# Moving matmul operands in SBUF: tiles 320 bytes later, and operands of h laid 256 columns apart instead of 272

### Which function is being tuned?

```python
# first block, two layers
h = rms_norm(x, norm_g[l]);  proj = h @ w_in[l]
y_pool, y_attn = ...                       # both times silu of a slice of proj
mkv = rms_norm(mem, mem_norm_g[l]) @ w_mem_kv[l];  y_mem = ...
merged = g0 * (y_pool @ w_branch[l, 0]) + g1 * (y_attn @ w_branch[l, 1]) + g2 * (y_mem @ w_branch[l, 2])
x = x + merged @ w_out[l]
# second block
h = rmsnorm(h_res, norm1_w);  proj = h @ w_in           # q, k, v, z, gates, short convolution
o_dn = gated_deltanet_bidir(...)
merged = sigmoid(gate_a) * (o_dn @ w_branch_dn) + sigmoid(gate_b) * (y_b_in @ w_branch_sc)
h_res = h_res + merged @ w_out
h2 = rmsnorm(h_res, norm2_w);  gu = h2 @ w_gate_up
h_res = h_res + (silu(gu[..., :D_FF]) * gu[..., D_FF:]) @ w_down
out = rmsnorm(h_res, final_norm_w)[:, N_META:]
```

### What was edited?

A tile `home_shift` of 80 columns (320 bytes in each partition) is put ahead of the tiles of scope `one`, so that all of the first block's own tiles lie 320 bytes later; those of scope `two` and the common ones stay. The operands of the two layers (normed input and merged branches), of the second output projection and of gate/up still lie in the memory of h_hi and h_lo, but now from column 80 of the flat tile with 256 columns for each k row, instead of from column 16 with 272. The units of the second block (hB, and the 272-column views) read h_hi and h_lo as before. The uses of hS in the other places are renamed in the same way as those shown (`hS_hi[l]`, `hW_hi`, `hG_hi`).

```diff
@@ -72,6 +72,7 @@
     FILL["y", _level] = (8 + 4 * _level, 9 + 4 * _level)
 DN_SCALE = P ** -0.5
 UNITS = 8
+LAYER0_AT, LAYER1_AT, OUT_AT, GATE_UP_AT = 80, 80, 80, 80
 PRE = 3
 GATE_STEPS = STEPS - 1
 META = 32
...
@@ -114,6 +115,7 @@
 
 
         with ExitStack() as one:
+            sb("home_shift", [P, 80], scope=one)
             bias = sb("bias", [P, HEADS, S], scope=one)
             mkT = sb("mkT", [P, LAYERS * MHEADS, S], scope=one)
             mv = sb("mv", [P, LAYERS, 2, 512], scope=one)
...
@@ -379,7 +381,15 @@
             nc.scalar.activation(dst, src, ACT.Copy).then_inc(act_evac, 1)
 
         tok = slice(NM, T)
-        xS, hS_hi, hS_lo, wideS = xT[:, :, tok], h_hi[:, :, tok], h_lo[:, :, tok], wide[:, :, tok]
+        xS, wideS = xT[:, :, tok], wide[:, :, tok]
+        hB_hi, hB_lo = h_hi[:, :, tok], h_lo[:, :, tok]
+
+        def dense(tile, at):
+            return tile[:, :, :].rearrange("p k n -> p (k n)")[:, at:at + KT * S].rearrange("p (k n) -> p k n", k=KT)
+
+        hS_hi, hS_lo = ([dense(tile, at) for at in (LAYER0_AT, LAYER1_AT)] for tile in (h_hi, h_lo))
+        hW_hi, hW_lo = (dense(tile, OUT_AT) for tile in (h_hi, h_lo))
+        hG_hi, hG_lo = (dense(tile, GATE_UP_AT) for tile in (h_hi, h_lo))
 
         G0 = MEM_GROUPS
         head_group = lambda l: G0 + LAYER_GROUPS * l if l else 0
...
@@ -639,7 +649,7 @@
 
                 act.wait_ge(n32_ready, 2 * l + half + 1)
                 ks = slice(4 * half, 4 * half + 4)
-                nc.scalar.activation(hS_hi[:, ks, :], h32[:, ks, :], ACT.Copy).then_inc(nhi_ready, 1)
+                nc.scalar.activation(hS_hi[l][:, ks, :], h32[:, ks, :], ACT.Copy).then_inc(nhi_ready, 1)
 
             def head(l):
 
...
@@ -1179,7 +1189,7 @@
 
                 dve.wait_ge(nhi_ready, 2 * l + half + 1)
                 ks = slice(4 * half, 4 * half + 4)
-                nc.vector.tensor_tensor(hS_lo[:, ks, :], h32[:, ks, :], hS_hi[:, ks, :].bitcast(F32), ALU.subtract).then_inc(nlo_ready, 1)
+                nc.vector.tensor_tensor(hS_lo[l][:, ks, :], h32[:, ks, :], hS_hi[l][:, ks, :].bitcast(F32), ALU.subtract).then_inc(nlo_ready, 1)
 
             def split_mem_lo(l, half):
 
...
@@ -1370,8 +1380,8 @@
 
                     dve.wait_ge(mhi_ready, 4 * l + s + 1)
                     ks = slice(2 * s, 2 * s + 2)
-                    nc.vector.scalar_tensor_tensor(out=hS_lo[:, ks, :], in0=merged[:, ks, :], scalar=0.5,
-                                                   in1=hS_hi[:, ks, :].bitcast(F32), op0=ALU.mult, op1=ALU.subtract).then_inc(mlo_ready, 1)
+                    nc.vector.scalar_tensor_tensor(out=hS_lo[l][:, ks, :], in0=merged[:, ks, :], scalar=0.5,
+                                                   in1=hS_hi[l][:, ks, :].bitcast(F32), op0=ALU.mult, op1=ALU.subtract).then_inc(mlo_ready, 1)
 
                 for br in range(0, 3):
                     for s in range(SLOTS):
...
@@ -1972,14 +1982,14 @@
                 pe.wait_ge(ikw_ready, l + 1)
                 for h in range(4):
                     index_products(h)
-                block_rows(pe, G + 3, 0, act_evac, SLOTS + E + 1, hS_hi, hS_lo)
+                block_rows(pe, G + 3, 0, act_evac, SLOTS + E + 1, hS_hi[l], hS_lo[l])
                 for h in range(4, HEADS):
                     pe.wait_ge(idx_relu, HEADS * l + h - 3)
                     index_products(h)
-                block_rows(pe, G + 3, 2, act_evac, SLOTS + E + 3, hS_hi, hS_lo)
+                block_rows(pe, G + 3, 2, act_evac, SLOTS + E + 3, hS_hi[l], hS_lo[l])
                 for g in range(0, 5):
                     for s in range(SLOTS):
-                        block_cols(pe, G + 4 + g, s, act_evac, SLOTS + E + 4 + 4 * g + s + 1, hS_hi, hS_lo)
+                        block_cols(pe, G + 4 + g, s, act_evac, SLOTS + E + 4 + 4 * g + s + 1, hS_hi[l], hS_lo[l])
 
                 def logits(i):
 
...
@@ -2076,9 +2086,9 @@
                         if (br, s) == (0, 0):
                             values(5)
                 D_wo = DVE_EVACS * l + 20
-                first_blocks(pe, G + 18, dve_evac, D_wo + 1, hS_hi, hS_lo, (mlo_ready, 4 * l + 1), 4)
+                first_blocks(pe, G + 18, dve_evac, D_wo + 1, hS_hi[l], hS_lo[l], (mlo_ready, 4 * l + 1), 4)
                 for n in range(AHEAD, KT):
-                    block_cols(pe, G + 18 + n // SLOTS, n % SLOTS, dve_evac, D_wo + n + 1, hS_hi, hS_lo)
+                    block_cols(pe, G + 18 + n // SLOTS, n % SLOTS, dve_evac, D_wo + n + 1, hS_hi[l], hS_lo[l])
                     if l == LAYERS - 1:
                         scaled_squares(n - AHEAD)
 
...
@@ -2369,7 +2379,7 @@
                     if w < EARLY:
                         block_cols(pe, G_GU + w, s, dve_evac, D2 + 40 + 4 * w + s + 1, ys_hi, ys_lo)
                     else:
-                        block_cols(pe, G_GU + w, s, dve_evac, D2 + 40 + 4 * w + s + 1, hS_hi, hS_lo,
+                        block_cols(pe, G_GU + w, s, dve_evac, D2 + 40 + 4 * w + s + 1, hG_hi, hG_lo,
                                    (nlo_ready, 2 * LAYERS + 3) if (w, s) == (EARLY, 0) else None)
             for w in range(0, 2):
                 for n in range(12):

...
```

More of the change, by code:

```diff
@@ L783, in _ @@
                             ks = slice(2 * s, 2 * s + 2)
-                            nc.scalar.activation(hS_hi[:, ks, :], merged[:, ks, :], ACT.Copy, scale=0.5).then_inc(mhi_ready, 1)
+                            nc.scalar.activation(hS_hi[l][:, ks, :], merged[:, ks, :], ACT.Copy, scale=0.5).then_inc(mhi_ready, 1)
                 for n in range(KT):
@@ L1063, in sum_hi @@
                 ks = slice(2 * q, 2 * q + 2)
-                nc.scalar.activation(hS_hi[:, ks, :], wideS[:, ks, :], ACT.Copy, scale=0.5).then_inc(mhi_ready, 1)
+                nc.scalar.activation(hW_hi[:, ks, :], wideS[:, ks, :], ACT.Copy, scale=0.5).then_inc(mhi_ready, 1)
             for w in range(2, 4):
@@ L1088, in norm2_hi @@
                 ks = slice(4 * half, 4 * half + 4)
-                nc.scalar.activation(hS_hi[:, ks, :], oS[:, ks, :], ACT.Copy).then_inc(nhi_ready, 1)
+                nc.scalar.activation(hG_hi[:, ks, :], oS[:, ks, :], ACT.Copy).then_inc(nhi_ready, 1)
             def next_hi(b):
@@ L1764, in sum_lo @@
                 ks = slice(2 * q, 2 * q + 2)
-                nc.vector.scalar_tensor_tensor(out=hS_lo[:, ks, :], in0=wideS[:, ks, :], scalar=0.5, in1=hS_hi[:, ks, :].bitcast(F32),
+                nc.vector.scalar_tensor_tensor(out=hW_lo[:, ks, :], in0=wideS[:, ks, :], scalar=0.5, in1=hW_hi[:, ks, :].bitcast(F32),
                                                op0=ALU.mult, op1=ALU.subtract).then_inc(mlo_ready, 1)
@@ L1791, in norm2_lo @@
                 ks = slice(4 * half, 4 * half + 4)
-                nc.vector.tensor_tensor(hS_lo[:, ks, :], oS[:, ks, :], hS_hi[:, ks, :].bitcast(F32), ALU.subtract).then_inc(nlo_ready, 1)
+                nc.vector.tensor_tensor(hG_lo[:, ks, :], oS[:, ks, :], hG_hi[:, ks, :].bitcast(F32), ALU.subtract).then_inc(nlo_ready, 1)
             dve.wait_ge(x_final, 1)
@@ L1954, in _ @@
                     free = (dve_evac, SLOTS + DVE_EVACS * l + 4 + s + 1) if l else (mv_evac, 4 * (LAYERS - 1) + s - s % 2 + 2)
-                    block_cols(pe, G + 2, s, *free, hS_hi, hS_lo, (nlo_ready, 2 * l + 1) if s == 0 else None)
+                    block_cols(pe, G + 2, s, *free, hS_hi[l], hS_lo[l], (nlo_ready, 2 * l + 1) if s == 0 else None)
                     if s == 0:
@@ L1958, in _ @@
                         for k in range(KT):
-                            with_hi(free_ps[1][0:72, 0:S], ikw_hi[:, k, :], hS_hi[:, k, :], hS_lo[:, k, :], k == 0)
+                            with_hi(free_ps[1][0:72, 0:S], ikw_hi[:, k, :], hS_hi[l][:, k, :], hS_lo[l][:, k, :], k == 0)
                         pe.wait_ge(ikwlo_ready, l + 1)
                         for k in range(KT):
-                            mm = nc.tensor.matmul(free_ps[1][0:72, 0:S], ikw_lo[:, k, :], hS_hi[:, k, :], start=False, stop=k == KT - 1)
+                            mm = nc.tensor.matmul(free_ps[1][0:72, 0:S], ikw_lo[:, k, :], hS_hi[l][:, k, :], start=False, stop=k == KT - 1)
                         mm.then_inc(ikw_done, 1)
@@ L2048, in _ @@
                     for s in range(SLOTS):
-                        block_cols(pe, G + 9 + i, s, act_evac, SLOTS + E + 24 + 4 * i + s + 1, hS_hi, hS_lo)
+                        block_cols(pe, G + 9 + i, s, act_evac, SLOTS + E + 24 + 4 * i + s + 1, hS_hi[l], hS_lo[l])
                         if s == 0 and i:
@@ L2154, in unit @@
                         pe.wait_ge(dve_evac, SLOTS + D2 + 2 * j + s // 3)
-                block_part(s, ks, *((h_hi, h_lo) if s < 2 else (hS_hi, hS_lo)))
+                block_part(s, ks, *((h_hi, h_lo) if s < 2 else (hB_hi, hB_lo)))
             def gate(j, s, G, evacs, ks):
@@ L2164, in gate @@
                         pe.wait_ge(dve_evac, SLOTS + D2 + 2 * j + 2)
-                block_part(s, ks, hS_hi, hS_lo)
+                block_part(s, ks, hB_hi, hB_lo)
```

(4 more changed lines are left out.)

### What did one profiled run look like?

The page is one execution under the profiler, slowest core; times in us unless marked ns, Lnnn a source line. Parts: engine busy times, 40 slices in busy tenths (PEclk is TensorE's granted clock), DMA queues, the critical chain, the costliest instruction groups (busy, mean ns, idle before and its releaser), DMA issues.

```text
span 1236.0 us, 26120 instructions
## 1 busy us (share of the span) xinstructions
PE 1196.5 (97%) x10852; PEld 1159.0 (94%) x10852; DVE 854.5 (69%) x1345; ACT 619.2 (50%) x1012; POOL 225.3 (18%) x250
## 2 busy tenths in 40 slices
PE   7999999999999999999998889999999999999997
PEld 6999999999999999999898789999999999999997
DVE  4855757666868567568698676686775788755554
ACT  6645455543645455536667633333334646544453
POOL 3000150002100430021001014372540061000001
PEclk9999999999999999999999889999999999999999
DMA  7654655445855644456645332323324666566654
GB/s 293 210 175 144 188 156 162 146 138 153 240 162 157 185 153 139 136 159 177 225 129 158 99 103 71 119 75 99 100 74 144 202 209 196 179 185 188 202 191 134
DMA packets 59941, 196.29 MB, mean 159 GB/s; under 512 B 6414, under 2 KB 14120, under 8 KB 59696
## 3 DMA queue, kind: packets, MB, share of 16 engines
q1 hardware_dynamic: 51136, 182.71, 47.9%
q10 hardware_dynamic: 8160, 9.53, 2.4%
q0 software_dynamic: 528, 2.40, 0.8%
HBM read 190.37 MB, written 4.23 MB: 157 GB/s over the span
## 4 chain that ended last, share of the span: by engine, by line
PE 84%; DVE 6%; ACT 3%; DVEq 3%; issue 2%; DMA 1%; POOLq 1%; ACTq 0%
PE stream_ps L307 18%; PE stream_ps L308 18%; PE stream_ps L322 14%; PE stream_ps L301 4%; PE stream_ps L302 4%; PE stream_ps L303 3%; DVE w_lo L293 2%; PE stream_ps L2074 2%; PE free_ps L2293 2%; PE free_ps L2305 2%; PE stream_ps L2387 2%; PE stream_ps L358 1%; PE stream_ps L363 1%; PE stream_ps L359 1%; DVE qkvT L1463 1%
## 5 line engine op out<-in xcount | busy, mean ns | idle before, releaser
L293 DVE TENSOR_TENSOR w_lo<-raw,w_hi 128x1024 fp32r<-128x1024 f32 x342 | 429.6, 1266 | 194.1 <-ACT w_hi L287 192.3
L287 ACT ACTIVATE w_hi<-raw 128x1024 fp32r<-128x1024 f32 x342 | 356.2, 1052 | 66.4 <-PE stream_ps L2074 26.7
L307 PE MATMUL stream_ps<-h_hi,w_hi 128*128 128x256 f32 (+1 forms) x1376 | 342.5, 287 | 2.2 <-DVE h_lo L1373 0.8
L308 PE MATMUL stream_ps<-h_lo,w_hi 128*128 128x256 f32 (+1 forms) x1376 | 335.6, 281 | 0.0
L307 PEld LDWEIGHTS stream_ps<-h_hi,w_hi 128*128 128x128 f32 x1376 | 259.4, 189 | 8.6 <-issue 4.2
L308 PEld LDWEIGHTS stream_ps<-h_lo,w_hi 128*128 128x128 f32 x1376 | 259.7, 189 | 0.5
L322 PE MATMUL stream_ps<-h_hi,w_lo 128*128 128x256 f32 (+1 forms) x1328 | 185.8, 282 | 4.0 <-DVE w_lo L293 4.0
L322 PEld LDWEIGHTS stream_ps<-h_hi,w_lo 128*128 128x128 f32 x1328 | 170.0, 189 | 4.7 <-DVE w_lo L293 4.7
L301 PE MATMUL stream_ps<-h_hi,w_hi 128*128 128x256 f32 (+1 forms) x384 | 118.4, 308 | 7.9 <-DVE w_lo L293 4.4
L303 PE MATMUL stream_ps<-h_hi,w_lo 128*128 128x256 f32 (+1 forms) x384 | 110.8, 289 | 0.0
L302 PE MATMUL stream_ps<-h_lo,w_hi 128*128 128x256 f32 (+1 forms) x384 | 110.8, 288 | 0.0
(11 more groups left out here) (445 smaller groups left out, 2258.0 us busy)
## 6 DMA issues: line engine op xcount, KB each, us to landing
raw<-stream_dram SPq DMA_DIRECT2D x342, 512.0 KB, 3.8
gate_spill<-gate_out ACTq DMA_DIRECT2D x16, 128.0 KB, 2.4
decay<-gate_spill POOLq DMA_DIRECT2D x2, 640.0 KB, 11.6
xT<-xT_dram SPq DMA_DIRECT2D x4, 272.0 KB, 5.5
wik<-wik_dram ACTq DMA_DIRECT2D x2, 544.0 KB, 6.3
mem_raw<-memT_dram SPq DMA_DIRECT2D x2, 512.0 KB, 5.6
hankel<-rel_scratch POOLq DMA_DIRECT2D x1, 1024.0 KB, 7.8
x_spill<-xT ACTq DMA_DIRECT2D x1, 1024.0 KB, 11.4
```

The source lines that it names most:

```text
L287: nc.scalar.activation(w_hi[s][:, :, :], raw[:, s, :].rearrange("p (k n) -> p k n", k=KT), ACT.Copy).then_inc(hi_ready, 1)
L293: nc.vector.tensor_tensor(w_lo[s][:, :, :], raw[:, s, :].rearrange("p (k n) -> p k n", k=KT), w_hi[s][:, :, :].bitcast(F32), ALU.subtract) ...
L307: nc.tensor.matmul(ps, l_hi, r_hi, start=first, stop=False)
L308: nc.tensor.matmul(ps, l_hi, r_lo, start=False, stop=False)
```

### How fast was the old version?

| | |
|---|---|
| time, median of 3 | 1235.68 us (1234.06 to 1237.06) |
| the profiled execution | 1237.92 us, its span 1236.0 us |
| granted TensorE clock, mean | 0.99 |
| PE busy | 1196.5 us (97%), 10852 matmuls |
| PEld busy | 1159.0 us (94%) |
| DVE busy | 854.5 us (69%) |
| ACT busy | 619.2 us (50%) |
| POOL busy | 225.3 us (18%) |
| DMA | 196.29 MB, mean 159 GB/s |
| chain that ended last | PE 84%; DVE 6%; ACT 3%; DVEq 3%; issue 2%; DMA 1%; POOLq 1% |

### What happened to the run time?

The kernel needs nearly the same time, 0.46% less.

The change makes the kernel a little faster: 1230.74 us median of 20 executions (1226.84 to 1234.01) against 1235.87 us for the kernel before (1234.06 to 1238.3, 20 executions). The ratio is 0.9954, 95% interval 0.9946 to 0.9963, so 4.6 to 6.7 us less. The forecast was 1229.7 us.

What follows compares the result with a forecast made beforehand. The prediction took TensorE's matmul pace, set by operand place, as the bound where the change acts; h 3.5, y 1.2, mem 0.8 and u about 0.5 us sum to 6.0 us less, giving 1229.7 us, range 1225.5 to 1233.5.

Steps and rivals of the forecast that it cites:

- bound by TensorE's pace where the change acts: In w_down and gate/up TensorE never rests, so the pace of one 256-column matmul matters more than the order of work.
- y and mem lose 2.1 ns at a multiple of 256 bytes: Products with y take 120.0 ns against f's 117.9; 576 matmuls with y give 1.2 us, 384 with mem 0.8 us.
- u about 0.5 us: Some 300 matmuls with u give about 0.5 us, since part of them waits for u_lo.
- The term of mem: The 384 matmuls with mem, durations 283 to 286 ns, were to give 0.8 us.
- h loses 0.9 ns for each of 3,900 matmuls: Strided h against f: 1 to 1.5 ns by durations, 0.5 by windows, 0.9 taken; some 3,900 matmuls give 3.5 us.
- The window count: In windows of 50 us f has 427 matmuls and h 425, 117.1 against 117.6 ns each, so h loses 0.5 ns.
- That pace follows the operand's place: Matmul pace goes by the operand's address modulo 256 bytes: f 64 past, y and mem at 0, h's rows through four remainders.
- the even spacing: Rival: spacing, not remainder, slows y; dense h falls to 120 ns, 4.7 us more, 1240.4 us; slower given 0.03.
- Stretches that ScalarE or VectorE end: Where ScalarE or VectorE ends the stretch, such as the second output projection, the change gives nothing more.
- The sum: Gains of h 3.5, y 1.2, mem 0.8 and u about 0.5 us make 6.0 us, nearly all on the chain.

### Why was the prediction right in its time and only half right in its cause?

**The main cause.** TensorE bounds the kernel (busy for 1196.5 us of the 1236.0 us span before, 97%), and the pace of its 256-column matmuls depends on where the streamed operand lies relative to the weights in use, modulo 256 bytes (117.8, 120.0 and 113.35 ns at different distances, below). With both at the same remainder a matmul starts every 120.0 ns; so did all with u, mem and y before. With the streamed operand 64 bytes on it starts every 117.8 ns, as nearly all do after the change (113.35 ns for h and mem where they are the loaded operand in most such blocks); with h strided by 1,088 bytes, so that its k rows walk through four remainders, every 118.4. That it is the distance and no address of its own was shown from both sides: with h dense at the weights' remainder the kernel took 1239.03 us, 8.3 us more than after the change, and h went to 120.0 ns; and with the weights moved by 64 bytes, to h's remainder, h at its unchanged address went from 117.8 to 120.0 ns too, while h in layer 1, left at the remainder that the weights had before they moved, ran at 113.35 ns and not at 120. So the weights' address alone changed the pace of h by 2.2 ns in layer 0 and gate/up. That the two reads meet in the memory was the author's guess; no run shows it.

**"The kernel is bound by TensorE's pace where the change acts."** Right. In gate/up TensorE is busy for the whole of a 70 us window, with 594 matmuls before and 596 after, and only the pace moved.

**"y and mem lose 2.1 ns at a multiple of 256 bytes, 2.0 us in all; u about 0.5 us."** Right for y: 120.0 against 117.8 ns is 2.2 ns, and by starts its 576 matmuls gain 1.3 us. The term of mem was too small. Half of its 384 matmuls have mem as the loaded operand, and these went to 113.35 ns, 6.65 ns less; by starts the stretch of mem gains 1.5 us where 0.8 were forecast. u gains 0.42 us in layer 1, and its five undisturbed blocks in layer 0, at 2.2 ns a matmul, some 0.3 us more. With the 320 bytes alone the kernel took 1232.34 us against 1235.67, 1.7 to 4.6 us less, which holds these three.

**"h loses 0.9 ns for each of 3,900 matmuls, 3.5 us."** The mechanism was right and the term too large. The forecast took a value between two readings, 1 to 1.5 ns from durations and 0.5 ns from the count in a window; the starts give 118.4 against 117.8, 0.6 ns, and added up over the stages h gains 2.6 us. The window count had been the better reading: the profile calls the ends of matmuls modelled, and the durations rest on them, while the pace by starts repeats to 0.1 ns. With the dense h alone the kernel took 1235.81 us against 1235.67, no difference; corrected by a fit for the longer time at the lower clock in its executions it is 1.5 us faster.

**"That pace follows the operand's place."** Confirmed for the place as such: y, moved by the 320 bytes, went from 120.0 to 117.8 ns, and h at column 64 instead of 80 from 117.8 to 120.0. The remainders hold when they are counted from the weights. In the programs built from these kernels w_hi begins at byte 67,712 and h_hi at 25,216, both 128 past a multiple of 256, and f_hi at 137,152, 64 further; y_hi goes from 162,944, the remainder of w_hi, to 163,264, 64 past it, and mem_hi and u_hi with it. After the change f_hi lies 69,440 bytes behind w_hi and y_hi 95,552, both 64 modulo 256, and both are read at 117.8 ns a matmul. So where the recorded texts say "a multiple of 256 bytes", it is the weights' remainder in the kernel before. The reason failed where it took the operand's own remainder, and for the streamed operands that didn't cost the forecast anything, since the change left the weights where they were. It is the distance from the weights. Nor is it the only thing: f ran at 276 ns in one kernel and at 279 in another with the same addresses.

**"If the even spacing is what makes y slow, dense h falls to 120 ns and the time is 1240.4 us."** The spacing is innocent, since y, still evenly spaced, came down to 117.8 ns. But the fall is real where the remainder is the weights': h dense at such a place gave 120.0 ns and 1239.03 us.

**"Stretches that ScalarE or VectorE end, such as the second output projection, give nothing more."** Wrong for the one that it names, by little: the second block's output projection gains 0.42 us by starts. The two output projections of the first block give nothing (-0.06 and -0.01 us).

**The sum.** 6.0 us were forecast and 4.6 to 6.7 us measured. By starts, 3.48 us come from the two layers, 0.84 us from the second block's output projection and gate/up, and 1.54 us from mem; what u gains in layer 0 is hidden in the profiled execution behind a stretch at the lower clock. That the sum came so near is in part luck: the term of h was 0.9 us too large and that of mem 0.7 us too small.

### What carries over to other kernels?

Where TensorE is busy for the whole of a stage, read the pace of its matmuls from their starts, by operand: groups of the same shape with means of 279 and 283 ns were the sign here that the place of the data matters. Then lay streamed operands so that they don't share the weights' remainder modulo 256 bytes (2.2 ns of 120 here), and try several distances in one kernel, one for each stage, since the best one was not 64 bytes: at 192 bytes this kernel took 1222.77 us, 7 to 8 us below the change studied. Before a fraction of a percent is put down to a change, look at the granted clock of both sides.

### What did the runs show of the hardware that had not been expected?

- There is a third, faster pace, 113.35 ns (durations of 276 ns): 6.65 ns below the slow one. The runs show it for h, u, ys and f as streamed operands and for h and mem as loaded ones.
- The pace is kept through a stage and can differ between stages with the same addresses. In none of the eight traces did it go from one of the three paces to another between two undisturbed blocks with the same operand that followed each other directly. In the kernel after the change the first whole block with h starts its matmuls every 113.4 ns, and so does one block in each layer where h is the loaded operand, and all other undisturbed ones every 117.8; with everything 192 bytes past the weights, h had 113.35 ns in gate/up and 117.8 in the second output projection; f had 113.3 ns in one kernel and 117.8 in the others. What picks the pace is open. No run tells whether the same kernel takes the same one in every execution; the times after the change spread over 7.2 us, those before over 4.2 us.
- Which operand is streamed matters too. With h or mem loaded and the weights streamed, a matmul could start every 113.35 ns at the same addresses at which the usual way round gave 117.8. With mem 192 bytes past the weights instead of 64 these blocks ran at 117.8 ns. Both fit the distance counted from the loaded to the streamed operand, 192 bytes for 113.35 ns and 64 for 117.8; but one block of h in each layer, loaded too, ran at 117.8 ns next to one at 113.35, so this is no full rule either.
- The distance of 32 bytes gave no single value: the pace was 120.0 ns in one stage and 116.65 in another.
- The time at the lower clock level differed from execution to execution of one kernel: mean granted clock 0.989 to 0.993 in the twenty after the change. In a fit over 70 executions of five kernels a microsecond at that level cost 0.42 us. Differences of 1 to 2 us between kernels can't be read from a few executions without it.
